# A two-layer hybrid attention trunk: another order of the attention work, and a setup that starts three projection units tile by tile

## The chip, the core and the metric

The kernel runs on one core of one Trainium2 chip. Times are microseconds (us) of the device. The engines of the core are named as in the profile: PE (TensorE, matrix products), ACT (ScalarE), DVE (VectorE), POOL (GpSimd) and SP (SyncE, which issues the DMA transfers). Each engine works off its own list of instructions in order and waits at semaphores for the others.

## The reference, cut to what matters

The input is 256 tokens of 1024 features, in float32. Each of two layers computes the following.

```
mod = silu(c) @ w_ada[l] + b_ada[l]          # shift, scale and gate, twice: 6 x 1024 columns
h = rms_norm(x, gain) * (1 + sc1) + sh1
proj = h @ w_in[l]                           # columns of four head groups, and small ones
A: softmax(q k + t5 bias), twice per head, o = p0 v - lambda p1 v, then a norm per head
B: causal softmax(q k + t5 bias)             # one MoBA block holds all 256 tokens
C: softmax(q k + cf_q - cf_k), cf = cumsum(log_sigmoid(f)); o * sigmoid(gc)
D: an indexer scores the keys, the top 64 per query are kept; latents are normed and projected to q, k, v
x = x + g1 * (concat(A, B, C, D) @ w_out[l])
x = x + g2 * ((silu(conv(gate)) * conv(value)) @ w_down)     # on a second adaLN norm
```

A last RMSNorm gives the output. Group D needs the indexer's choice, group C the forget gate's cumulative sum.

## The kernel before, in words

Activations lie transposed in SBUF, as 8 feature tiles of 128 x 256. Every large product is made of three fp32r products: each float32 operand is split in a high and a low part (`w_hi` by ACT in `split_hi`, `w_lo` by DVE in `split_lo`; `act_hi` by ACT, `act_lo` by DVE), and `product3` (L787 to L789) adds hi x hi, lo x hi and hi x lo. A **unit** is a 1024 x 256 block of weights: 8 tiles `k`, two halves of 3 products each, so 48 products. The input projection has 12 units (`IN_UNITS`). Units 0 to 2 are the "tail": unit 0 the 72 narrow columns (24 products), units 1 and 2 the latents, the gate of C and the forget logits. Units 3 to 11 are q, k, v of groups A, B, C. Units 12 to 15 are the output projection. Three buffers take the weights as they are loaded and split (`RAW` = 3), so unit n is loaded and split only once unit n - 3 has been used.

The adaLN products (`ada`, L801) read float32 weights straight from four further buffers (`direct`). They are made in **pairs** of 256-column blocks into one bank. ACT copies the bank to `ada_row` (`take_rows`, L1198), PE transposes the row (`ada_turn`, L817), and DVE reduces and adds it into `mod` (`take_mod`, L1446 and L1449). The next `ada` waits for that `mod`.

`layer_schedule` is a list of steps that sets the order on every engine at once: PE, ACT, DVE, POOL and SP each walk the same list and issue their own part of each step. So a step that stands behind another in the list stands behind it on each engine that both use. Steps in it: `unit` (i, from tile, to tile), `evac` (ACT copies the finished bank), `split_hi`, `split_lo`, `pair`, `pair_turn`, `latents_norm`, `latents` (the transposes of the normed latents, L1028 and L1033), `latents_up` (L1044), `forget` (the gate's exponential and logarithm on ACT and DVE), `forget_up` (products of the cumulative sum, L1068 to L1077; ACT then writes `own_bias`), `index` (one head of the indexer), `choose` (one of 8 rounds of top-8 on DVE), and for the 20 attention maps (`MAPS`) `scores`, `softmax`, `probs` (transposes), `values` and `heads`. The helper `maps(n)` issues for a stretch: `probs` of the maps scored last, `values` of those turned last, `scores` and `softmax` of the next n. `turn` transposes a group's finished heads (L1112) and splits them into `act_hi` and `act_lo`, which the output units read.

Before layer 0 stands the setup. The eight adaLN units of shift and scale are loaded in their order (pair u holds units u and u + 1), all four pairs are made and turned, then `amplitudes` gives all 8 tiles of `amp`. Only then does `modulated` make the activations, which units 0 and 1 take tile by tile.

Of the kernel before, what the change touches and what calls it, by code (L numbers as in the profile page):

```python
# [58 lines left out]
MAPS = [(0, h, c) for h in range(4) for c in range(2)] + [(g, h, 0) for g in (1, 2, 3) for h in range(4)]  # L59
# [55 lines left out]

def direct_units():


    units = [("ada", 0, u) for u in range(SETUP_ADA)]
# [13 lines left out]
def layer_schedule(l):  # L133
# [7 lines left out]
    turning = []  # L141
# [3 lines left out]

    def next_pair():
        turning.append(late.pop(0))
        s.append(turning[0])

    def turn_pair():  # L150
        if turning:
            s.append(("pair_turn",) + turning.pop()[1:])
# [11 lines left out]
    def maps(n):  # L164

        nonlocal scored, turned
        for m in scored:
            s.append(("probs", m))
# [9 lines left out]
    for k in range(KT):  # L178
        s += [("unit", 0, k, k + 1), ("unit", 1, k, k + 1)]
    s += [("evac", 0), ("evac", 1), ("narrow", 0)]  # L180
    s += early[0:1]
    s += [("split_hi", 3), ("latents_norm", 0), ("split_lo", 3), ("unit", 2, 0, 4)]
    s += [("pair_turn",) + e[1:] for e in early[0:1]] + [("pair_turn",) + p for p in gap[0:1]]
    s += early[1:2]
    s += [("unit", 2, 4, KT), ("evac", 2), ("latents", 0)]
    s += [("pair_turn",) + e[1:] for e in early[1:2]] + [("pair_turn",) + p for p in gap[1:2]]
    s += [("split_hi", 4), ("split_lo", 4)]
    s += [("split_hi", 5), ("split_lo", 5), ("forget", 0)]
    for i in range(3, NI):
        s.append(("unit", i, 0, KT // 2))  # L190
        turn_pair()
        s += [("unit", i, KT // 2, KT), ("evac", i)]
        if i in (5, 7, 9, 11):
            next_pair()
        if i == 3:
            s.append(("latents_up", 0))
        if i == 4:
            s += [("forget_up", 0), ("index", 0), ("index", 1)]
        if i == 5:
            s += [("index", 2), ("index", 3)]  # L200
        s.append(("split_hi", i + RAW))
        if i >= 5:
            maps(2)
        if i != NI - 1:
            s.append(("split_lo", i + RAW))
        if i >= 5:
            s += choose[:2 if i in (6, 7) else 1]
            choose = choose[2 if i in (6, 7) else 1:]
# [26 lines left out]
def trunk(nc, x, c, w_ada, b_ada, norm1_gain, w_in, f_bias, diff_lambda, diff_subln_gain, w_dq_up,  # L235
# [8 lines left out]
    with ExitStack() as ctx:  # L244
# [301 lines left out]
        def _(sp):  # L546
# [83 lines left out]
            for a in range(3, 6):  # L630
                load_direct(a)
# [1105 lines left out]
```

## Time and profile before

| what | us |
|---|---|
| median of 3 runs | 806.14 |
| lowest and highest | 805.44, 811.21 |
| the profiled execution | 809.06 |
| its span, first to last instruction | 807.3 |
| PE busy in it | 749.2 |
| DVE, ACT, POOL busy | 498.9, 395.4, 122.0 |
| mean granted clock of PE | 0.961 |

The span is what the engines' instructions cover; the execution's own time has the ends beside it. A busy PE is one with a matrix product in its pipeline. The granted clock is a share of full rate: 1.00 is the upper, 0.50 the lower level. An engine's pause is given with the instruction on another engine that ended it.

### The profile page before, as it was taken

What the parts mean: (1) busy time and instruction counts of PE and PEld (TensorE: products, weight loads), DVE (VectorE), ACT (ScalarE), POOL (GpSimd) and SP (SyncE); (2) the same over time, 40 slices, a digit from 0 to 9 for tenths busy, and PEclk for the clock granted to TensorE, in tenths of its full rate; (3) what the DMA queues carried; (4) which work ended last, traced back from release to release, by engine and by line L of the source; (5) the groups of instructions that cost most, each with busy time, mean ns of one, the idle gap of its engine ahead of it and who ended that gap; (6) DMA issues with size and microseconds to landing.
All of it is one profiled execution on the core that took longest, in us unless ns stands there. A gap on an engine that the chain in (4) does not pass through costs nothing.

```text
span 807.3 us, 14968 instructions
## 1 busy us (share of the span) xinstructions
PE 749.2 (93%) x6249; PEld 700.9 (87%) x6249; DVE 498.9 (62%) x876; ACT 395.4 (49%) x633; POOL 122.0 (15%) x91
## 2 busy tenths in 40 slices
PE   5788989989997999999999999998999999999996
PEld 2477879968797999999998888887879999999996
DVE  1252467753678697897756536774376667666655
ACT  2252654432463755646444655443356454545442
POOL 1000100030413355554001010003040000000001
PEclk9689999979998999999999999998999999999998
DMA  9999986560455668575855596665044564545511
GB/s 295 337 283 276 297 284 201 183 209 1 157 173 193 195 225 267 202 261 192 275 183 174 183 325 223 209 202 165 1 157 143 177 204 162 204 161 205 162 48 53
DMA packets 139543, 158.37 MB, mean 196 GB/s; under 512 B 4931, under 2 KB 133076, under 8 KB 139476
## 3 DMA queue, kind: packets, MB, share of 16 engines
q1 hardware_dynamic: 139476, 157.41, 60.8%
q8 instruction: 50, 0.82, 0.4%
q14 instruction: 17, 0.14, 0.1%
HBM read 155.76 MB, written 1.64 MB: 195 GB/s over the span
## 4 chain that ended last, share of the span: by engine, by line
PE 78%; DVE 5%; ACT 3%; issue 2%; POOL 0%; DVEq 0%; POOLq 0%; ACTq 0%
PE bank L787 22%; PE bank L788 21%; PE bank L789 21%; PE bank L801 3%; DVE w_lo L1411 2%; PE bank L1090 2%; ACT w_hi L1180 1%; PE bank L1103 1%; PE bank L1102 1%; PE bank L1101 1%; PE bank L817 1%; PE bank L841 1%; PE bank L986 1%; PE bank L984 1%; ACT work L1327 1%
## 5 line engine op out<-in xcount | busy, mean ns | idle before, releaser
L787 PE MATMUL bank<-act_hi,w_hi 128*128 128x256 f32 (+1 forms) x1040 | 301.2, 290 | 9.4 <-DVE work L1669 3.5
L1411 DVE TENSOR_TENSOR w_lo<-raw,w_hi 128x2048 fp32r<-128x2048 f32 (+1 forms) x98 | 234.1, 2390 | 113.3 <-ACT w_hi L1180 113.3
L789 PE MATMUL bank<-act_hi,w_lo 128*128 128x256 f32 (+1 forms) x1040 | 296.9, 285 | 0.0
L788 PE MATMUL bank<-act_lo,w_hi 128*128 128x256 f32 (+1 forms) x1040 | 296.9, 285 | 0.0
L1180 ACT ACTIVATE w_hi<-raw 128x2048 fp32r<-128x2048 f32 (+1 forms) x98 | 184.8, 1889 | 157.1 <-PE bank L789 150.4
L787 PEld LDWEIGHTS bank<-act_hi,w_hi 128*128 128x128 f32 (+1 forms) x1040 | 201.3, 194 | 17.1 <-issue 11.8
L788 PEld LDWEIGHTS bank<-act_lo,w_hi 128*128 128x128 f32 (+1 forms) x1040 | 201.5, 194 | 0.1
L789 PEld LDWEIGHTS bank<-act_hi,w_lo 128*128 128x128 f32 (+1 forms) x1040 | 201.3, 194 | 0.0
L787 PE MATMUL bank<-mlp_hi,w_hi 128*128 128x256 f32 x352 | 101.2, 288 | 7.9 <-DVE mod L1446 4.7
L788 PE MATMUL bank<-mlp_lo,w_hi 128*128 128x256 f32 x352 | 100.8, 286 | 0.0
L789 PE MATMUL bank<-mlp_hi,w_lo 128*128 128x256 f32 x352 | 100.7, 286 | 0.0
L1669 DVE SCALAR_TENSOR_TENSOR work<-bank,vec,work 128x254 f32<-128x254 f32 (+1 forms) x176 | 76.5, 476 | 19.9 <-ACT work L1362 18.3
L787 PEld LDWEIGHTS bank<-mlp_hi,w_hi 128*128 128x128 f32 x352 | 68.8, 196 | 8.6 <-DVE mod L1446 5.1
L788 PEld LDWEIGHTS bank<-mlp_lo,w_hi 128*128 128x128 f32 x352 | 68.8, 195 | 0.0
L789 PEld LDWEIGHTS bank<-mlp_hi,w_lo 128*128 128x128 f32 x352 | 68.8, 195 | 0.0
L724 POOL TENSOR_TENSOR work<-work 128x256 f32<-128x256 f32 x13 | 20.6, 1583 | 315.3 <-ACT work L1186 314.6
L1362 ACT ACTIVATE work<-bank,vec 128x256 f32<-128x256 f32 x88 | 44.1, 551 | 25.2 <-PE bank L789 25.2
L1327 ACT ACTIVATE work<-work,low 128x128 f32<-128x128 f32 x80 | 35.4, 445 | 40.1 <-DVE low L1585 40.1
L801 PE MATMUL bank<-direct,cond 128*32 128x256 f32 x640 | 45.9, 427 | 7.5 <-DMA direct<-in_w_ada 5.7
L787 PE MATMUL bank<-w_hi,act_hi 128*128 128x256 f32 x160 | 47.2, 295 | 0.1
L788 PE MATMUL bank<-w_lo,act_hi 128*128 128x256 f32 x160 | 46.0, 288 | 0.0
L789 PE MATMUL bank<-w_hi,act_lo 128*128 128x256 f32 x160 | 46.0, 287 | 0.0
(179 smaller groups left out, 888.8 us busy)
## 6 DMA issues: line engine op xcount, KB each, us to landing
direct<-in_w_ada SPq DMA_DIRECT2D x48, 1024.0 KB, 10.3
raw<-in_w_ffn_up SPq DMA_DIRECT2D x44, 1024.0 KB, 5.1
raw<-in_w_in SPq DMA_DIRECT2D x22, 1024.0 KB, 6.9
raw<-in_w_ffn_down SPq DMA_DIRECT2D x22, 1024.0 KB, 5.0
raw<-in_w_out SPq DMA_DIRECT2D x8, 1024.0 KB, 5.3
bias<-toeplitz SPq DMA_DIRECT2D x4, 384.0 KB, 10.5
heads_out<-in_x SPq DMA_DIRECT2D x1, 1024.0 KB, 8.7
out<-heads_out SPq DMA_DIRECT2D x2, 512.0 KB, 3.1
```

Of the source, the lines that this page charges most:

```text
L724: nc.gpsimd.tensor_tensor(wide[:, 0, :], wide[:, 0, :], wide[:, k, :], ALU.add).then_inc(pair_summed, 1)
L787: pe.matmul(dst, lh, rh, start=first, stop=False, skip_group_check=check)
L788: pe.matmul(dst, lh, rl, start=False, stop=False, skip_group_check=check)
L789: return pe.matmul(dst, ll, rh, start=False, stop=last, skip_group_check=check)
L801: mm = pe.matmul(pair_bank(l, u)[32 * g:32 * g + 32, half * UC:(half + 1) * UC], cond[:, k, :], w[:, k, :], start=(i == 0), stop=(i == 1))
L817: mm = pe.transpose(pair_bank(l, u)[:, ct * P:(ct + 1) * P], ada_row[:, ct * P:(ct + 1) * P], ident[:, :])
L1090: mm = pe.transpose(bank[4 + n % 2][:, b * P:(b + 1) * P], soft[i % 3][:, b, :], ident[:, :])
L1180: nc.scalar.activation(w_hi[n % RAW][:, 0:KT * width], raw[n % RAW][:, 0:KT * width], ACT.Copy).then_inc(hi_done, 1)
L1327: nc.scalar.activation(part, part, ACT.Exp, bias=low[:, i % 3, t:t + 1], scale=-1.0, accum_out=rsum[:, (i // 4) % 2, t, i % 4:i % 4 + 1]). ...
L1362: nc.scalar.activation(conv[:, which, f, :], bank[which][:, f * SEQ:(f + 1) * SEQ], ACT.Identity, scale=vec[:, l, V_W2 + ch:V_W2 + ch + 1] ...
L1411: nc.vector.tensor_tensor(w_lo[n % RAW][:, s], raw[n % RAW][:, s], w_hi[n % RAW][:, s].bitcast(F32), ALU.subtract).then_inc(lo_done, 1)
L1669: ins = nc.vector.scalar_tensor_tensor(dst, bank[which][:, f * SEQ:(f + 1) * SEQ - lag], vec[:, l, tap + ch:tap + ch + 1], dst, ALU.mult, ...
```

## The change

Four things change.

1. **The setup goes by feature tiles.** A first pair now holds unit u/2 of the shift and unit u/2 + 4 of the scale, so that one pair gives shift and scale of two feature tiles (`pair_units`, `first_mod`). Behind each pair DVE and ACT make those two tiles of the activations, and PE takes units 0 and 1, later unit 2, over them (`first_units`). x and the weights of units 0 and 1 are loaded earlier, unit 3 in the setup. The T5 bucket product moves behind the second pair.
2. **Layer 0 then starts with tiles 6 and 7** of units 0, 1 and 2, and goes on with the first pair and unit 3.
3. **The groups' order is A, B, D, C** in the maps and the output units (`TURNS`, `OUT_K`), with `chosen_bias` of its own for D, made by POOL right behind the last `choose`. Group A's turned heads go to `mlp_hi` and `mlp_lo`.
4. **The attention is spread by half units**: `maps(2)` now stands after half a unit in places where it stood after a whole one. Some buffers of `work` move to `heads_out` and `v_sb`.

```diff
-MAPS = [(0, h, c) for h in range(4) for c in range(2)] + [(g, h, 0) for g in (1, 2, 3) for h in range(4)]
+MAPS = [(0, h, c) for h in range(4) for c in range(2)] + [(g, h, 0) for g in (1, 3, 2) for h in range(4)]
+TURNS = [0, 1, 3, 2]
...
+def pair_units(l, u):
+
+    return (u // 2, u // 2 + SETUP_ADA // 2) if l == 0 and u < SETUP_ADA else (u, u + 1)
...
+    if l == 0:
+        s += [("unit", i, 6, KT) for i in range(3)]
+        s += [("evac", 0), ("evac", 1), ("evac", 2), ("narrow", 0), early[0], ("split_hi", 3), ("latents_norm", 0),
+              ("split_lo", 3), ("split_hi", 4), ("split_lo", 4), ("unit", 3, 0, 4), ("pair_turn",) + early[0][1:],
+              early[1], ("unit", 3, 4, KT), ("evac", 3), ("latents", 0), ("split_hi", 5), ("split_lo", 5), ("forget", 0)]
...
+    split(6)
+    first_half(4)
+    if l == 0:
+        s += [("pair_turn",) + early[1][1:], ("latents_up", 0)]
+        second_half(4)
+        s += [("index", 0), ("index", 1), ("forget_up", 0), ("index", 2), ("index", 3)]
...
+    s.append(("split_hi", 11))
+    maps(2)
+    s.append(("split_lo", 11))
+    choice()
+    first_half(9)
+    pair_turn()
+    second_half(9)
+    s.append(("split_hi", NI))
+    maps(2)
+    s.append(("split_lo", NI))
+    pair()
+    first_half(10)
+    maps(2)
+    second_half(10)
+    s.append(("split_hi", NI + 1))
+    pair_turn()
+    maps(2)
+    s.append(("split_lo", NI + 1))
+    first_half(11)
+    s.append(("turn", 0))
+    maps(2)
+    second_half(11)
+    s += [("split_hi", NI + 2), ("unit", NI, 0, 2), ("turn", 1)]
...
+            ada_half(0, 0, 0, 0)
+            mean_of(0)
+            ada_half(0, 0, 1, 0)
+            spread(0)
+            ada_turn(0, 0)
...
+            first_units(0, 2)
+            ada(0, 2)
+            ada_turn(0, 2)
...
+            first_units(2, 4)
+            ada(0, 4)
+            ada_turn(0, 4)
+            first_units(4, 6)
+            unit_product(0, 2, bank[2], None, 0, 4)
+            ada(0, 6)
+            unit_product(0, 2, bank[2], None, 4, 6)
+            ada_turn(0, 6)
```

In the changed kernel the same instructions carry other line numbers: `product3` L858 to L860, `ada` L872, `ada_turn` L888, `take_rows` L1282, `split_hi` L1264, `probs` L1172.

How the order moves on ACT in layer 0, from the latents' copies to those of `latents_up`. Before, the row copy of the second pair (L1198) follows the latents' copies (L1277, L1279) at once:

```order
L1277 ACTIVATE work<-bank 128x512 [waits latT_ready]
L1279 ACTIVATE kiT<-bank 128x256
L1198 ACTIVATE ada_row<-bank 128x512 [waits ada_turned,direct_used]
L1180 ACTIVATE w_hi<-raw 128x2048 [waits unit_used,raw_in1]
L1180 ACTIVATE w_hi<-raw 128x2048 [waits unit_used,raw_in2]
L1295 ACTIVATE fz<-fz 128x8 [waits fz_ready]
L1296 ACTIVATE tail<-tail 128x2x256
L1299 ACT_TABLE_LOAD
L1299 ACTIVATE fz<-fz,one 128x8 [waits fe_ready]
```

Now, with the row copy as L1282:

```order
L1366 ACTIVATE heads_out<-bank 128x512 [waits latT_ready]
L1368 ACTIVATE kiT<-bank 128x256
L1264 ACTIVATE w_hi<-raw 128x2048 [waits unit_used,raw_in2]
L1384 ACTIVATE fz<-fz 128x8 [waits fz_ready]
L1385 ACTIVATE tail<-tail 128x2x256
L1388 ACT_TABLE_LOAD
L1388 ACTIVATE fz<-fz,one 128x8 [waits fe_ready]
L1264 ACTIVATE w_hi<-raw 128x2048 [waits unit_used,raw_in0]
L1282 ACTIVATE ada_row<-bank 128x512 [waits ada_turned,direct_used]
```

The second pair's row copy has moved behind the forget gate and two `split_hi`; on PE its transposes (L888) stand ahead of `latents_up`.

On ACT in both layers, around the fourth pair of a layer (pair 16), behind the exponentials of maps 14 and 15 (L1416), now:

```order
L1416 ACTIVATE work,rsum<-work,low 128x256 [waits low_ready]
L1357 ACTIVATE qkT<-bank 128x512 [waits unit_used]
L1264 ACTIVATE w_hi<-raw 128x2048 [waits unit_used,raw_in1]
L1282 ACTIVATE ada_row<-bank 128x512 [waits ada_turned,direct_used]
L1426 ACTIVATE work<-bank 128x384 [waits pv_ready,t_ready]
```

Before, a row copy of this kind stood directly behind exponentials and ahead of the evacuation of a unit:

```order
L1327 ACTIVATE work,rsum<-work,low 128x256 [waits low_ready]
L1198 ACTIVATE ada_row<-bank 128x512 [waits ada_turned,direct_used]
L1268 ACTIVATE qkT<-bank 128x512 [waits unit_used]
L1180 ACTIVATE w_hi<-raw 128x2048 [waits unit_used,raw_in1]
L1337 ACTIVATE work<-bank 128x384 [waits pv_ready,t_ready]
```

The copy now follows unit 10's evacuation (L1357) and the split of unit 13's weights (L1264).

## Rows read from the trace of the kernel before

**Rows 1.** The page, busy time of each engine, with its share of the span

```profile
PE 749.2 (93%) x6249; PEld 700.9 (87%) x6249; DVE 498.9 (62%) x876; ACT 395.4 (49%) x633; POOL 122.0 (15%) x91
```

**Rows 2.** Waits of PE, 0 to 260 us: total, times, longest

```profile
PE bank L817 <- ACT ada_row L1198: 4.9, 4, 1.5
...
PE bank L1090 <- DVE act_lo L1641: 2.6, 2, 1.5
...
PE bank L787 <- DVE w_lo L1411: 1.6, 1, 1.6
PE bank L1076 <- ACT v_sb L1291: 1.4, 1, 1.4
PE bank L801 <- DVE mod L1446: 1.2, 1, 1.2
PE bank L1112 <- DVE heads_out L1618: 0.8, 1, 0.8
...
PE bank L1112 <- DVE heads_out L1636: 0.6, 1, 0.6
PE bank L1090 <- ACT work L1327: 0.6, 1, 0.6
PE bank L984 <- ACT work L1305: 0.6, 1, 0.6
```

**Rows 3.** Busy time by stretch: length, five engines, then PEclk, DMA share, GB/s

```profile
160.00:180.00 20.00, 16.23 (x115) 13.22 (x116) 11.44 (x36) 8.99 (x24) 6.53 (x8) 0.74 0.59 186
300.00:400.00 100.00, 100.00 (x837) 100.00 (x836) 78.72 (x76) 58.12 (x74) 42.74 (x17) 1.00 0.70 233
540.00:560.00 20.00, 16.24 (x126) 13.23 (x118) 11.72 (x36) 8.93 (x24) 6.53 (x8) 0.83 0.65 209
20.00:40.00 20.00, 14.52 (x112) 8.46 (x112) 5.11 (x15) 5.53 (x10) 0.71 (x1) 0.61 1.10 339
```

**Rows 4.** Timeline of PE in the setup: start, duration, instruction, pause ahead of it

```profile
13.97 2.40 PE L945 MATMUL bank<-ident,heads_out 128*128 128x128 f32 x10 [0.50 <-DMA heads_out<-in_x]
...
38.55 1.08 PE L801 MATMUL bank<-direct,cond 128*32 128x256 f32 x8 [1.08 <-DMA direct<-in_w_ada]
...
45.80 0.46 PE L787 MATMUL bank<-act_hi,w_hi 128*72 128x256 f32 x1 [1.82 <-DVE act_lo L1426]
...
57.15 1.93 PE L801 MATMUL bank<-direct,cond 128*32 128x256 f32 x32
...
68.59 0.38 PE L1028 MATMUL bank<-ident,work 128*128 128x128 f32 x2
```

**Rows 5.** Timeline of ACT and DVE in the setup

```profile
15.92 3.25 ACT L1186 ACTIVATE work<-xT 128x256 f32<-128x256 f32 x8 [1.58 <-DVE xT L1473]
...
43.05 0.17 DVE L1446 TENSOR_REDUCE mod<-bank 128x4 f32<-128x16 f32 x1 [1.06 <-PE bank L817]
...
44.11 0.87 DVE L1430 SCALAR_TENSOR_TENSOR work<-xT,amp,bank 128x256 f32<-128x256 f32 x2 [0.42 <-PE bank L863]
```

**Rows 6.** Timeline of DVE: norm of the latents and unit 3's `split_lo`

```profile
58.06 0.29 DVE L1516 CUSTOM_DVE_ANT_0 work<-tail 128x128 f32<-128x128 f32 x1 [3.41 <-ACT tail L1252]
...
61.33 2.28 DVE L1411 TENSOR_TENSOR w_lo<-raw,w_hi 128x2048 fp32r<-128x2048 f32 x1
```

**Rows 7.** Timeline of ACT: a row copy, `split_hi` 5, the forget gate's logarithm

```profile
70.20 0.60 ACT L1198 ACTIVATE ada_row<-bank 128x512 f32<-128x512 f32 x1
...
79.20 1.91 ACT L1180 ACTIVATE w_hi<-raw 128x2048 fp32r<-128x2048 f32 x1 [6.60 <-DMA raw<-in_w_in]
...
85.88 0.30 ACT L1299 ACTIVATE fz<-fz,one 128x8 f32<-128x8 f32 x1
```

**Rows 8.** Timeline of PE and ACT: last forget product, two relus

```profile
92.83 0.38 PE L1077 MATMUL bank<-upto,work 128*128 128x128 f32 x2
...
95.73 0.92 ACT L1305 ACTIVATE work<-bank 128x384 f32<-128x384 f32 x2
```

**Rows 9.** Timeline of PE and ACT: scores 10 and 11, end of their exponentials

```profile
153.45 0.60 PE L986 MATMUL bank<-qkT 64*128 64x256 f32 x4
...
158.62 0.18 ACT L1327 ACTIVATION_READ_ACCUMULATOR work<-work,low 128x1 f32 x1
```

More of the change, by code:

```diff
@@ L166, in maps @@
         nonlocal scored, turned
-        for m in scored:
-            s.append(("probs", m))
+        s.extend(("probs", m) for m in scored)
         values(turned)
@@ L176, in maps @@
             s.append(("softmax", m))
[L178 to L186, printed above, removed]
@@ L187, in layer_schedule, with split @@
-    s += [("split_hi", 4), ("split_lo", 4)]
-    s += [("split_hi", 5), ("split_lo", 5), ("forget", 0)]
-    for i in range(3, NI):
-        s.append(("unit", i, 0, KT // 2))
[L191 to L208, printed above, removed]
+    def split(i):
+        s.extend([("split_hi", i), ("split_lo", i)])
@@ new lines, in choice, with pair, pair_turn @@
+    def choice():
+        s.append(choose.pop(0))
+    def pair():
+        s.append(late[0])
+    def pair_turn():
+        s.append(("pair_turn",) + late.pop(0)[1:])
+    if l == 0:
[3 more added lines that the diff above has]
+              early[1], ("unit", 3, 4, KT), ("evac", 3), ("latents", 0), ("split_hi", 5), ("split_lo", 5), ("forget", 0)]
+    else:
+        for k in range(KT):
+            s += [("unit", 0, k, k + 1), ("unit", 1, k, k + 1)]
+        s += [("evac", 0), ("evac", 1), ("narrow", 0)]
+        s += [("split_hi", 3), ("latents_norm", 0), ("split_lo", 3), ("unit", 2, 0, 4)]
+        s += [("pair_turn",) + p for p in gap[0:1]]
+        s += [("unit", 2, 4, KT), ("evac", 2), ("latents", 0)]
+        s += [("pair_turn",) + p for p in gap[1:2]]
+        s += [("split_hi", 4), ("split_lo", 4)]
+        s += [("split_hi", 5), ("split_lo", 5), ("forget", 0)]
+        s += [("unit", 3, 0, KT), ("evac", 3), ("latents_up", 0)]
@@ new lines, in layer_schedule @@
+    s += [("probs", m) for m in scored]
+    s += [("split_lo", NI + 2), ("unit", NI + 1, 0, 2), ("turn", 2)]
+    values(turned)
+    s.append(("unit", NI, 2, 4))
+    values(scored)
+    pair()
+    s += [("unit", NI + 1, 2, 4), ("unit", NI, 4, 6)]
+    pair_turn()
+    s += [("turn", 3), ("unit", NI + 1, 4, 6), ("unit", NI + 2, 0, 3)]
+    assert not late and not choose and at[0] == NM
+    for i, k0 in ((NI, 6), (NI + 1, 6), (NI + 2, 3), (NI + 3, 0)):
+        s.append(("unit", i, k0, KT))
@@ L894, in unit_product @@
                 token_rows = i < NI and IN_UNITS[i][0] in ("tail", "v")
-                for k in range(k0, k1):
+                out = NI <= i < NI + NO
+                for at in range(k0, k1):
+                    k = OUT_K[at] if out else at
+                    hi, lo = heads_act(k) if out else (act_hi[:, k, :], act_lo[:, k, :])
                     for t in range(2):
```

257 lines of the change are left out of this document (149 added, 108 removed).

## The prediction

> **What bounds the kernel now.** I read the engines' busy time first, then TensorE's waits, then the clock, then the timelines of the two places that the change rewrites. TensorE (PE) is busy 93% of the span [rows 1], and in the MLP it never pauses: 837 products in 100 us [rows 3], 0.12 us each. So a change of order can only touch PE's pauses and the time in which its clock is at the lower of its two levels (1.2 and 2.4 GHz). Pauses sit in the setup and in each layer's attention. In the first 260 us PE waits 4.9 us for copies of `ada_row`, of which 1.5 is at the second pair's turn of layer 0 and 1.5 behind the first softmax; 1.4 for `v_sb`; 0.6 for the indexer's relu; at the end of attention 2.6 + 0.8 + 0.6 + 0.6 = 4.6 us; and 1.6 for the last output unit's `w_lo` [rows 2]. Layer 1 repeats the attention pauses. The clock row is 0.74 in 160 to 180 us and 0.83 in 540 to 560 us, so 20 x 0.26 = 5.2 and 20 x 0.17 = 3.4 us of full rate are missing there, some of it while PE waited [rows 3]; I count 4.3 and 3.0.
>
> Prices used below: half a unit (24 products) 3.0 us [rows 3], an ada pair 1.9 us [rows 4], a copy of `ada_row` 0.6, `split_hi` of a unit 1.9 [rows 7], `split_lo` 2.3 [rows 6].
>
> **A. Setup: when are units 0, 1 and 2 done?** Before, unit 1 ended at 57.1 and unit 2 at 68.6 [rows 4]. That stretch also did two ada pairs (3.9), one turn (0.6), one wait for `mod` (1.2) and the narrow transposes (0.3); without them it would end at 62.7, the mark to beat.
> Now: x is issued second, but the first rows stand behind one ada unit, 1 MiB, about 3 us at 339 GB/s [rows 3]. The x transposes, at 13.97 before [rows 4] with two such units ahead, start near 12.3 (bounds 11 and 14). The squares end 5.2 us after that start [rows 4, 5], at 17.5; the means take about 2.5, the root and its spread 1.7, the turn and the constant rows 1.5: 22.9. ScalarE then copies `vec` (0.6) and splits units 0 and 1 (2.5) before the first two `act_hi` (0.9), VectorE follows with 3.0 us of `split_lo`: both units can be multiplied from about 30 on. From there PE has 120 products (14.3), three pairs (5.8), three turns (1.5) and the bucket product (about 0.9): 22.5 us. Between them stand waits that nothing fills. From the reduction of `mod` at 43.05 and `wide` at 44.11 to the first product at 45.80 [rows 4, 5], one tile pair costs 0.1 + 0.7 + 1.7 = 2.5 us behind its turn: in part covered for the second pair (1.4 left), bare for the third (2.5, with 0.7 for the row copy ahead of it) and the fourth (2.5). Unit 2's `w_lo` is queued behind the third pair on both engines: 1.9. Sum 9.0. With 2.6 us because the first products run at the lower clock, 30.3 + 22.5 + 9.0 + 2.6 = 64.4. These pauses should cost the clock again; I take 2.5 us: 67. **A = +4.2**, bounds 0 and +8.
>
> **B. Layer 0, from there to the end of the forget products.** Two waits are long, and both follow from the queues' order.
> First, unit 2 used to run under the norm of the latents and the splits of unit 3. Now only the narrow transposes (0.3) and a pair (1.9) stand ahead of unit 3. VectorE needs 58.06 to 63.6 for the norm and `split_lo` [rows 6], 5.6 us, and starts about 1.1 us after the units: 6.7 - 2.2 = 4.5 us of waiting.
> Second, PE runs half of unit 4 (3.0) and then the turn of the second pair. ScalarE reaches that row copy only behind the latents' copies (1.0), `split_hi` 5, the forget gate and `split_hi` 6. From the start of `split_hi` 5 to the gate's logarithm took 79.20 to 86.18 = 7.0 us [rows 7], since VectorE's `split_lo` 5 is inside. So 1.0 + 7.0 + 1.9 + 0.6 = 10.5, less 3.0: 7.4 us of waiting. Then `latents_up` waits for `mod`, which VectorE takes behind `split_lo` 6: 1.3 more. With 0.4 for the same reason at the first pair the waits are 13.6 us. Before they were 1.2 + 1.5 + 1.4 = 4.0 [rows 2]. ScalarE's wait for the load ahead of 79.20 [rows 7] will go, which shortens nothing, since the chain is counted from its start. Clock: two falls at about 2 us, against about 1.7 before: +2.3. **B = +12**, bounds +9 and +14.
>
> **C. Attention, in each layer.** MAPS, `choose` and the splits keep their work; I walked PE, ScalarE and VectorE in parallel from the forget products (mark 0).
> - Index products 2 and 3 come straight behind the forget products and their relus behind eight `own_bias` copies. Before, forget ended at 93.2 and the relus came at 95.73 to 96.6 under a unit [rows 8]. Now the scores wait 2.6 us (before 0.6).
> - The turn of pair 14 stands a half unit behind scores 10. Those scores ended at 154.05, their exponentials, behind `heads` and `subln`, at 158.8 [rows 9]; the row copy adds 0.6, PE has 3.0: 2.35 us of wait. The old wait of 1.5 behind the first softmax goes.
> - The turn of pair 16 stands directly behind unit 10, but its copy behind unit 10's evacuation and `split_hi` 13: 0.5 + 1.9 + 0.6 + 0.1 = 3.1.
> - `heads` of quad 0 delays one softmax: 0.6. The turns of groups A and B hold `probs` 17 and 19 through copy and subtraction: 1.1 and 1.3. D, C and the last output units are covered, also the 1.6 us for `w_lo`.
> Waits now 11.0, before 0.6 + 1.5 + 4.6 + 1.6 = 8.3: +2.7. Clock: 2.6, 2.35 and 3.1 us of pause are each between the 1.6 us that left it up and the 4.6 us stretch of pauses that brought it down; I take about 5 us in each layer against 4.3 and 3.0. **C = +3.4 and +4.7.** GpSimd now adds `chosen_bias` at once behind the last `choose`, two softmaxes ahead of its use: nothing.
>
> On that clock the rows at 160 to 180 us show a fall with pauses of 0.6, 0.6 and 1.5 us close together, and none is seen for the single 1.6 us. The Trainium skill (TensorE: Matmul & The Clock Gate, "HAM oscillation — how this bites in real kernels") tells that a pause returns the array to half rate and that each restart pays the warm-up anew, so gaps are to be closed rather than scattered. By that rule this change, which trades one bad stretch for several pauses, is the fourth case below.
>
> **Sum.** 4.2 + 12 + 3.4 + 4.7 = 24.3 on the profiled execution's 809.1: 833.4. That execution stands 2.9 us above the median of the runs, 806.1, so the forecast for the median is **830**.
>
> **The cases.**
> 1. As summed, 822 to 838: chance 0.58.
> 2. The clock holds. A at 0, B's waits 9.6 less the 1.7 of clock lost there before, C's +2.7 in each layer with 4.3 and 3.0 won back: 7.9 + 2.7 - 4.3 + 2.7 - 3.0 = 6.0, near 812. For it: the 1.6 us pause without a fall. Against: pauses of 4.5 and 7.4 us. Chance 0.17, half of it within 1%.
> 3. **The other side: the setup is bound by loads alone.** The last ada unit came at 38.55 [rows 4]; a unit more stands ahead of it, so 41. If the splits and products of units 0 to 2 all fit before, only a half product (1.0), a turn (1.1), the tile chain (2.5) and the last 30 products (3.6) follow: about 50 instead of 62.7, so -12.7. With case 2's B and attention: -12.7 + 7.9 - 1.6 - 0.3 = -6.7, 799 (793 to 804). It decides at the end of unit 2: below about 56.7, with the clock held, the kernel is faster. Against: ScalarE and VectorE between 23 and 30, and four serial tile chains. Chance 0.09.
> 4. Every pause of 2 us or more brings the clock down, at 2 to 3 us each: eleven of them, 27 us instead of the 16 counted: 838 to 845. Chance 0.12.
> 5. The work moved does not matter, waits are only renamed: 806. Chance 0.04.
>
> **Numbers.** 830; the range 811 to 841 leaves out case 3, case 5 and the top of case 4. A measurement of this kernel can tell about 1% (8 us) from no change. Faster by over 1% is the lower half of case 3: 0.05. Within 1% are its upper half, case 5 and half of case 2: 0.16. Slower by over 1%: 0.79.
>
> **What would show it.** In the profile after: PE's first dense product near 28 to 30 and the end of unit 2 near 67; waits of about 4.5 us for `w_lo` of unit 3 and of about 7 us for `ada_row` ahead of `latents_up`, the longest of the run; waits for `ada_row` of 2 to 3 us twice in each layer's attention; the tail's old waits for `act_lo` shortened to about 1.2. The prediction fails if ScalarE reaches the second pair's row copy within 4 us of the latents' transposes, if unit 2 ends before 60, or if PEclk in the attention is at full rate throughout.

## The result, and the profile after

The changed kernel takes **837.5 us** (median of 4 runs, 836.6 to 839.7) against 808.4 us for the kernel before on the same chip (4 runs, 805.4 to 811.2): a ratio of 1.036, 95% interval 1.031 to 1.042. It is slower by 29 us. The profiled execution took 838.4 us with a span of 836.7; the one of before has a span of 807.3, so the spans differ by 29.4 us, and that is the number taken apart below.

The page after, busy time of each engine; it answers to [rows 1]:

```profile
PE 755.7 (90%) x6249; PEld 709.0 (85%) x6249; DVE 497.8 (59%) x879; ACT 395.8 (47%) x633; POOL 115.9 (14%) x91
```

PE has as many instructions as before and is busy 6.5 us longer, while its mean granted clock went from 0.961 to 0.944, so I put the 6.5 us down to the clock; the other 22.9 of the 29.4 us are pauses.

Waits of PE, 0 to 290 us of the kernel after (total, times, longest); they answer to [rows 2]:

```profile
PE bank L888 <- ACT ada_row L1282: 14.0, 5, 7.2
PE bank L858 <- DVE w_lo L1501: 12.7, 4, 5.1
...
PE bank L858 <- DVE act_lo L1516: 6.7, 3, 2.5
...
PE bank L1066 <- ACT heads_out L1394: 2.3, 1, 2.3
...
PE bank L1172 <- DVE act_lo L1743: 1.5, 1, 1.5
PE bank L1172 <- DVE mlp_lo L1743: 1.1, 1, 1.1
PE bank L1126 <- issue: 0.9, 1, 0.9
```

Waits for `ada_row` went from 4.9 to 14.0 us, those for `w_lo` from 1.6 to 12.7. The tail's waits for the split of turned heads stay as they were: before 1.5 and 1.1 us, both for `act_lo` (2.6 in [rows 2]), now 1.5 for `act_lo` and 1.1 for `mlp_lo`. What went from the end of attention are the four shorter ones, for `heads_out`, `low` and the exponentials (2.4 us in all), and the 1.6 for the last output unit's `w_lo`.

Busy time by stretch, kernel after, columns as in [rows 3]:

```profile
180.00:200.00 20.00, 15.94 (x99) 14.40 (x98) 7.54 (x25) 7.70 (x21) 0.00 (x0) 0.74 0.39 129
300.00:400.00 100.00, 100.00 (x838) 100.00 (x837) 83.43 (x76) 58.44 (x74) 49.05 (x20) 1.00 0.73 242
560.00:580.00 20.00, 17.03 (x125) 15.17 (x114) 7.32 (x29) 7.92 (x24) 0.00 (x0) 0.79 0.61 195
```

The MLP's order is untouched (838 products in 100 us, before 837). The granted clock of the attention's bad stretches is 0.74 and 0.79.

Timeline of PE after (start, duration, instruction, pause ahead of it), the main pauses that the change made in the head and the attention of layer 0:

```profile
74.87 0.55 PE L858 MATMUL bank<-act_hi,w_hi 128*128 128x256 f32 x1 [4.67 <-DVE w_lo L1501]
...
96.77 1.12 PE L888 MATMUL bank<-ident,ada_row 128*128 128x128 f32 x4 [7.24 <-ACT ada_row L1282]
98.81 1.19 PE L1126 MATMUL bank<-heads_out,direct 128*128 128x256 f32 x2 [0.93 <-issue]
...
115.35 0.75 PE L1066 MATMUL bank<-qkT 32*128 32x128 f32 x3 [2.26 <-ACT heads_out L1394]
...
165.08 0.91 PE L888 MATMUL bank<-ident,ada_row 128*128 128x128 f32 x4 [2.24 <-ACT ada_row L1282]
...
186.69 1.11 PE L888 MATMUL bank<-ident,ada_row 128*128 128x128 f32 x4 [2.97 <-ACT ada_row L1282]
```

To see what stands ahead of the longest one, take ScalarE's timeline up to the copy that releases it:

```profile
86.70 0.60 ACT L1366 ACTIVATE heads_out<-bank 128x512 f32<-128x512 f32 x1
87.19 0.38 ACT L1368 ACTIVATE kiT<-bank 128x256 f32<-128x256 f32 x1
87.45 1.92 ACT L1264 ACTIVATE w_hi<-raw 128x2048 fp32r<-128x2048 f32 x1
92.09 0.21 ACT L1384 ACTIVATE fz<-fz 128x8 f32<-128x8 f32 x1 [2.72 <-DVE fz L1640]
92.20 0.61 ACT L1385 ACTIVATE tail<-tail 128x512 f32<-128x512 f32 x1
92.83 1.28 ACT L1388 ACT_TABLE_LOAD   x1
94.13 0.30 ACT L1388 ACTIVATE fz<-fz,one 128x8 f32<-128x8 f32 x1
94.33 1.89 ACT L1264 ACTIVATE w_hi<-raw 128x2048 fp32r<-128x2048 f32 x1
96.14 0.58 ACT L1282 ACTIVATE ada_row<-bank 128x512 f32<-128x512 f32 x1
```

A copy of 0.58 us, whose bank has been full since 83, stands behind two splits, a wait for VectorE and the table load. Nothing in that list is needed by the turn.

**Where the time lies.** Each kernel's span is cut at four kinds of marks on PE: the narrow transposes (end of the setup), the last forget product of a layer, and the first product of the means of squares ahead of the MLP and of layer 1. "Idle" is the length less PE's busy time. The head of a layer is what lies between the setup (or the MLP before) and the last forget product. One shift of work is in these columns: the kernel before has all four heads' index products behind that mark, the changed one has two of them ahead of it (0.9 us), e5 and b1 to b5 all four (1.7 us). So much has moved from each "att." into the head before it. The experiments' rows are read from their profiled executions.

```
             setup  head 0  att. 0  MLP 0  head 1  att. 1  rest   span   idle in att. 0, 1
before        56.9    36.3   121.4  214.4    44.1   120.3  213.9  807.3   8.7   8.7
after         68.0    44.2   124.5  214.7    46.6   124.4  214.2  836.7  10.3  10.3
e1            68.8    35.0   123.1  214.2    45.2   123.0  214.2  823.5  10.3  10.3
e2            66.0    43.6   121.5  214.8    46.6   120.2  214.0  826.7  10.3  10.3
e3            68.2    44.2   113.0  213.3    48.2   114.3  213.9  815.2   5.1   5.1
e4            53.4    43.2   124.5  214.6    46.6   124.5  214.1  820.9  10.3  10.3
f1            69.1    44.0   118.7  214.0    46.6   120.2  213.9  826.5   5.2   5.2
s1            52.5    56.4   120.2  214.7    46.6   124.5  214.2  829.0  10.3  10.3
e5            66.3    46.1   116.1  214.7    47.6   120.0  215.7  826.6   7.5   7.2
b1            54.9    48.3   109.0  214.5    46.2   110.6  214.0  797.6   2.2   2.3
b2            68.5    40.3   110.6  214.6    46.2   109.1  215.6  804.9   2.2   2.3
b3            56.7    40.2   107.6  214.3    47.1   107.6  214.1  787.5   2.2   2.2
b4            54.0    42.1   110.6  213.1    49.3   107.6  215.6  792.4   2.2   2.3
```

### The profile page after: what moved, and what is told of

It is laid out like the page before. It is cut to its first block and busy times, and to the rows that moved or that the text cites. A ratio compares the mean times of both kernels' runs of the same rounds, so it can differ in the third digit from the quotient of the medians.

```text
span 836.7 us, 15015 instructions
## 1 busy us (share of the span) xinstructions
PE 755.7 (90%) x6249; PEld 709.0 (85%) x6249; DVE 497.8 (59%) x879; ACT 395.8 (47%) x633; POOL 115.9 (14%) x91
## 5 line engine op out<-in xcount | busy, mean ns | idle before, releaser
L858 PE MATMUL bank<-act_hi,w_hi 128*128 128x256 f32 (+1 forms) x1008 | 292.2, 290 | 20.0 <-DVE w_lo L1501 9.7
L859 PE MATMUL bank<-act_lo,w_hi 128*128 128x256 f32 (+1 forms) x1008 | 287.8, 286 | 0.0
L860 PE MATMUL bank<-act_hi,w_lo 128*128 128x256 f32 (+1 forms) x1008 | 287.6, 285 | 0.0
L1264 ACT ACTIVATE w_hi<-raw 128x2048 fp32r<-128x2048 f32 (+1 forms) x98 | 184.7, 1889 | 149.7 <-PE bank L860 149.4
L858 PEld LDWEIGHTS bank<-act_hi,w_hi 128*128 128x128 f32 (+1 forms) x1008 | 195.1, 194 | 29.9 <-issue 25.8
L859 PEld LDWEIGHTS bank<-act_lo,w_hi 128*128 128x128 f32 (+1 forms) x1008 | 195.2, 194 | 0.1
L860 PEld LDWEIGHTS bank<-act_hi,w_lo 128*128 128x128 f32 (+1 forms) x1008 | 195.1, 194 | 0.0
L858 PE MATMUL bank<-mlp_hi,w_hi 128*128 128x256 f32 x384 | 110.1, 287 | 9.2 <-DVE mod L1536 6.0
L859 PE MATMUL bank<-mlp_lo,w_hi 128*128 128x256 f32 x384 | 109.5, 285 | 0.0
L860 PE MATMUL bank<-mlp_hi,w_lo 128*128 128x256 f32 x384 | 109.4, 285 | 0.0
L858 PEld LDWEIGHTS bank<-mlp_hi,w_hi 128*128 128x128 f32 x384 | 74.6, 194 | 9.9 <-DVE mod L1536 6.4
L860 PEld LDWEIGHTS bank<-mlp_hi,w_lo 128*128 128x128 f32 x384 | 74.5, 194 | 0.0
L1452 ACT ACTIVATE work<-bank,vec 128x256 f32<-128x256 f32 x88 | 44.2, 552 | 26.2 <-PE bank L860 26.2
L858 PE MATMUL bank<-w_hi,act_hi 128*128 128x256 f32 x160 | 50.6, 316 | 2.9 <-DVE w_lo L1501 2.9
L1416 ACT ACTIVATE work<-work,low 128x128 f32<-128x128 f32 x80 | 35.4, 445 | 35.6 <-DVE low L1687 35.6
L779 POOL TENSOR_TENSOR direct<-direct 128x1024 f32<-128x1024 f32 (+1 forms) x16 | 44.6, 2785 | 31.6 <-ACT direct L1290 30.7
L860 PE MATMUL bank<-w_hi,act_lo 128*128 128x256 f32 x160 | 48.7, 304 | 0.0
```

Source lines behind the costliest of these rows:

```text
L779: nc.gpsimd.tensor_tensor(w[:, 0:m], w[:, 0:m], w[:, m:2 * m], ALU.add).then_inc(ada_added, 1)
L858: pe.matmul(dst, lh, rh, start=first, stop=False, skip_group_check=check)
L859: pe.matmul(dst, lh, rl, start=False, stop=False, skip_group_check=check)
L860: return pe.matmul(dst, ll, rh, start=False, stop=last, skip_group_check=check)
L1264: nc.scalar.activation(w_hi[n % RAW][:, 0:KT * width], raw[n % RAW][:, 0:KT * width], ACT.Copy).then_inc(hi_done, 1)
L1416: nc.scalar.activation(part, part, ACT.Exp, bias=low[:, i % 3, t:t + 1], scale=-1.0, accum_out=rsum[:, (i // 4) % 2, t, i % 4:i % 4 + 1]). ...
```

## The experiments

All are edits of the changed kernel unless said otherwise; each ratio is to the kernel before on the same chip, with its 95% interval. The changed kernel itself ran only in the first group, and the experiments in four later ones, each on a chip of its own. The kernel before had medians of 807.3 to 809.1 us in all five groups, so a difference from 837.5 is good to about 2 us.

### e4: the setup and the head of before, the changed attention

```diff
-(pairs by feature tiles; units 0, 1, 2 tile by tile between them)
+(setup, queue of loads and schedule up to `latents_up` as in before.py)
```

> The setup and the head of layer 0 are those of the kernel before (pairs of neighbouring ada units, units 0 and 1 tile by tile, unit 2 under the norm of the latents); the attention from unit 4 on is the changed one. My theory: setup (+5.4) and layer 0 up to the forget products (+12.7) carry 18 us of the loss and the attention the rest. Expected 818 us, between 815 and 822: the forget products of layer 0 end within 1 us of 93, the wait of 7.2 us for ada_row and the wait of 4.7 us for w_lo are gone, and the two turns in each layer's attention (2.2 and 3.0 us) are still there. Rival, the half-unit order of the attention loses it all and the setup only shows it: 833 us or more. Rival, the attention costs nothing by itself and suffers from the late setup: 808 us.

Measured 821.1 us, ratio to before 1.014 [1.010, 1.018]. Setup and head together take 96.6 us against 112.2 after and 93.2 before: **15.7 us of the loss lie in the setup and the head of layer 0**, and both attentions stay at 124.5. Both rivals fall, since the time is neither 833 nor 808, and the theory's 815 to 822 holds. One of its signs does not: the forget products end at 96.6 us, 3.4 later than before, and not within 1 us of 93. The head alone is 43.2 us for 36.3 (the setup came out 3.5 shorter). The index products now stand half a unit earlier and wait 7.4 us for ScalarE's copies of `latents_up`, while ScalarE had waited 7.8 us for a load of weights. So the half-unit order has a price of its own there too.

### e1: the turn of the second pair directly behind the latents

```diff
-... ("latents", 0), ("split_hi", 5) ...   first_half(4); ("pair_turn", 0, 10); ("latents_up", 0)
+... ("latents", 0), ("pair_turn", 0, 10), ("split_hi", 5) ...   first_half(4); ("latents_up", 0)
```

> Only the turn of layer 0's second pair moves: directly behind the latents' transposes instead of behind the first half of unit 4. My theory (the copy of ada_row stood in ScalarE's queue behind two splits and the forget gate): the wait falls from 7.2 + 0.9 us to about 1.6 us, and about 1 us of clock comes back, so 829 to 831 us against 837.5. Rival, the wait is only renamed, since TensorE then comes earlier to the next operand that is late (w_lo of unit 4 or 5, or the latents' products): 835 to 838 us, and the profile shows a new wait of several us between the latents and the index products.

Measured 823.8 us, ratio to before 1.018 [1.014, 1.022], 13.7 us less than the changed kernel. PE's pause at that turn:

```profile
88.77 0.65 PE L888 MATMUL bank<-ident,ada_row 128*128 128x128 f32 x4 [1.45 <-ACT ada_row L1282]
```

It is 1.45 us instead of 7.24 + 0.93. The head shrank by 9.2 us: 6.7 of waits less a new one of 0.8 for `v_sb`, the rest clock. Another 1.4 us came back in each of att. 0, head 1 and att. 1, where nothing had moved. The queue explanation holds. The time is 5 us below the expected 829 to 831, by what the clock did in the head (3.2 us where 1 was expected) and later (4.2).

### e2: unit 3 split first

```diff
-("evac", 0), ("evac", 1), ("evac", 2), ("narrow", 0), pair 8, ("split_hi", 3), ("latents_norm", 0), ("split_lo", 3)
+("evac", 0), ("split_hi", 3), ("split_lo", 3), ("evac", 1), ("evac", 2), ("narrow", 0), pair 8, ("latents_norm", 0)
```

> Only the order of layer 0's first steps changes: ScalarE splits unit 3 directly behind the first evacuation, and VectorE takes its low half ahead of the norm of the latents. My theory: w_lo of unit 3 is ready within 0.5 us of the time at which TensorE wants it, so the wait of 4.7 us goes, about 832 us. Rival, the norm is then late for the latents' transposes and the wait reappears there: 836 us or more, with a wait for latn of 3 us or more.

Measured 828.7 us, ratio 1.024 [1.021, 1.028]. The time fell more than the theory said, but not for its reason. The wait for `w_lo` is gone, and PE's timeline shows what stands in its place:

```profile
73.67 1.38 PE L872 MATMUL bank<-direct,cond 128*32 128x256 f32 x16 [1.98 <-DMA direct<-in_w_ada]
...
77.24 1.94 PE L872 MATMUL bank<-direct,cond 128*32 128x256 f32 x16 [2.19 <-DMA direct<-in_w_ada]
```

4.17 us for loads, where 4.67 us for `w_lo` were saved. The head shrank by 0.6 us. Another 2.0 us are in the setup and 7.2 in the two attentions, where nothing was moved and the pauses are equal to those of the kernel after. Without the table by stretch this would have passed for a confirmation.

### e3: the two late pair turns of each attention

```diff
 second_half(8):  ("unit", 8, 4, 8)
+                 ("pair_turn", l, 14)
                  ("evac", 8)
-first_half(9); ("pair_turn", l, 14); second_half(9)
+first_half(9); second_half(9)
-first_half(10); maps(2); second_half(10); ("split_hi", 13); ("pair_turn", l, 16)
+first_half(10); ("pair_turn", l, 16); maps(2); second_half(10); ("split_hi", 13)
```

> Only the turns of the second and third late pair of each layer move: the second directly behind unit 8, ahead of its evacuation and split, and the third directly behind the first half of unit 10, ahead of the softmaxes and the split. My theory: the four waits for ada_row of 2.2, 3.0, 2.3 and 3.0 us shrink to 0.5 or less each, and 1 to 2 us of clock come back in each layer: 824 to 828 us. Rival, ScalarE is the bound in that stretch and the wait moves to the next probabilities: 834 to 838 us. Rival on the clock, only the pauses count and the clock does not come back: 828 to 829 us with PEclk still at 0.74 and 0.79 in the two slices.

Measured 816.0 us (10 runs), ratio 1.010 [1.006, 1.013]: **21.5 us less than the changed kernel**, for two steps moved in each layer. The wait for `ada_row` is gone at all four places, and no new one appears: in both attentions idle fell from 10.3 to 5.1 us. They became 11.5 and 10.1 us shorter, so about half of the gain is clock. My expectation of 824 to 828 had only 1 to 2 us of clock in each layer.

### f1: the same pauses, but busy

```diff
 def ada_turn(l, u):
+    if u in (14, 16):
+        b, i, n = (0, 8, 5) if u == 14 else (1, 9, 7)
+        pe.wait_ge(in_read, NI * l + i + 1)
+        for _ in range(n):
+            pe.matmul(bank[b][:, 0:SEQ], ident[:, :], upto[:, :], start=True, stop=True)
     pe.wait_ge(ada_rows, pair_no[(l, u)] + 1)
```

> The changed kernel with its order as it is, and throwaway products of ident and upto (5 and 7, each 128x128 by 128x256, into the unit bank that is free) ahead of the two turns in each layer's attention, so that TensorE computes while it would wait for ada_row. Nothing arrives earlier. Theory, the clock falls because TensorE pauses there: each layer keeps its length of waits but loses about 2 us to the clock instead of 8.8, so 824 to 828 us against 837.5, and PEclk is 1.00 where it was 0.84 and 0.91. Rival, the clock follows something else (the lower share of dense products, the other engines' load): 837 to 840 us with PEclk as before, and the gain of the earlier turns came from unseen waits.

Measured 828.3 us, ratio 1.026 [1.021, 1.031], 9.2 us less than without the extra work. The throwaway products take 2.32 and 3.19 us where PE had paused 2.24 and 2.97, so the turns come no earlier relative to their copies. Busy time by stretch of the first 100 us of layer 0's attention (length, PE busy, PEclk, DMA share, GB/s), first after, then f1:

```profile
112.00:132.00 20.00, 17.74 (x150) 0.91 0.59 183
132.00:152.00 20.00, 19.76 (x172) 1.00 0.57 187
152.00:172.00 20.00, 17.76 (x155) 0.91 0.42 138
172.00:192.00 20.00, 17.03 (x141) 0.85 0.71 231
192.00:212.00 20.00, 17.42 (x133) 0.90 0.00 1
```

```profile
113.00:133.00 20.00, 17.75 (x149) 0.91 0.59 185
133.00:153.00 20.00, 19.75 (x171) 1.00 0.56 185
153.00:173.00 20.00, 19.93 (x186) 1.00 0.44 140
173.00:193.00 20.00, 20.00 (x172) 1.00 0.72 230
193.00:213.00 20.00, 17.42 (x164) 1.00 0.03 7
```

The last three rows read 0.91, 0.85, 0.90 with pauses and 1.00 with busy ones. The attention is 5.8 us shorter in layer 0 and 4.2 in layer 1, for two pauses in each: **the pauses bring the clock down.** The first row is 0.91 in both, behind the wait of 2.26 us for the relu, which f1 left alone. The other runs bear the cause out, but they give no fixed price. Six kernels keep both pauses (after, e1, e2, e4, s1, e5). In each of their twelve attentions the clock falls around one or both, and from 48 to 84 us behind the forget mark, which covers both turns, between 1.7 and 6.8 us of full rate are missing (6.8 in both layers of the changed kernel). In f1, e3 and b1 to b5, where the two are filled or gone, nothing is missing at the two turns. Since equal pauses cost 1.7 in one layer and 6.8 in another, f1's 5.8 and 4.2 us show that the pauses are the cause, not what one of them costs.

### s1: the setup one pair ahead

```diff
-first_units(0, 2); ada(0, 2); ada_turn(0, 2); bucket product; first_units(2, 4); ada(0, 4); ada_turn(0, 4)
-first_units(4, 6); unit 2 0:4; ada(0, 6); unit 2 4:6; ada_turn(0, 6)
+ada(0, 2); ada_turn(0, 2); first_units(0, 2); bucket product; ada(0, 4); ada_turn(0, 4); first_units(2, 4)
+unit 2 0:4; ada(0, 6); ada_turn(0, 6); first_units(4, 6); unit 2 4:6
```

> Only the setup changes: each ada pair and its turn stand one pair of tiles ahead of the products that need them, and unit 2 is split ahead of the third pair's row copy. Theory (the setup's loss is the serial chain of row copy, mod, wide, act_lo behind each turn, 2.5 us three times, and w_lo of unit 2): units 0 to 2 end at 54 to 57 us instead of 68.1, 825 us. Rival, the loads bound it: TensorE then waits for w_ada and in layer 0 for raw of units 4 and 5, the units end after 62, or what is won there is lost again before the forget products: 832 us or more.

Measured 832.7 us, ratio 1.032 [1.027, 1.037]. The units end at 52.5 us, 15.5 earlier, and then the head takes 56.4 us instead of 44.2. PE's timeline in the head shows why:

```profile
59.28 0.55 PE L858 MATMUL bank<-act_hi,w_hi 128*128 128x256 f32 x1 [3.04 <-DVE w_lo L1501]
73.84 1.93 PE L872 MATMUL bank<-direct,cond 128*32 128x256 f32 x16 [8.13 <-DMA direct<-in_w_ada]
76.85 1.94 PE L872 MATMUL bank<-direct,cond 128*32 128x256 f32 x16 [1.08 <-DMA direct<-in_w_ada]
94.29 1.11 PE L888 MATMUL bank<-ident,ada_row 128*128 128x128 f32 x4 [7.24 <-ACT ada_row L1282]
```

PE idles 21.9 us there instead of 13.2, above all for the load of the second late pair. Of the 15.5 us won at the first mark 3.4 are left at the second. The theory holds for the setup alone, where the units ended even before the expected 54 to 57. For the time the rival (loads) is the right one: the gain is lost again before the forget products, and the median of 832.7 is near its 832.

### e5: index and tail

```diff
-("index", 0), ("index", 1), ("forget_up", 0), ("index", 2), ("index", 3)
+("index", 0), ("index", 1), ("index", 2), ("index", 3), ("forget_up", 0)
-first_half(11); ("turn", 0); maps(2); second_half(11); ("split_hi", 14); ("unit", 12, 0, 2); ("turn", 1); probs
+("turn", 0); first_half(11); maps(2); ("unit", 11, 4, 8); ("turn", 1); ("evac", 11); ("unit", 12, 0, 2); probs; ("split_hi", 14)
```

> Two small moves in both layers: index products 2 and 3 ahead of the forget products, and the turns of groups A and B half a unit earlier (A ahead of unit 11, B directly behind it, with the split of the third output unit behind the probabilities). Theory: the waits of 2.3, 1.1 and 1.5 us in each layer fall below 0.6 each, so 830 us, and by what the clock then does 827 to 832. Rival, the split that is moved back is late for the third output unit, or the own_bias copies hold the first softmax: 836 us or more, with a wait for w_lo or for soft.

Measured 828.4 us, ratio 1.026 [1.022, 1.031], within the expectation. Idle in the attentions fell by 2.8 and 3.1 us: the waits of 2.3 and 1.5 us went and that of 1.1 fell to 0.3 and nothing. In their place `probs` waits in both layers 2.0 us in all for ScalarE's exponentials (longest 1.4), where it had waited 0.2, so the sign "below 0.6 each" held only in part. The waits for `w_lo` stay at 12.7 us in all, as after, so no split came late.

### b1 and b2: all edits, with and without the setup one

b1 is e1 + e2 + e3 + e5 + s1, b2 is e1 + e2 + e3 + e5:

```diff
 b2: e1, e2, e3, e5
+b1: the same with the setup order of s1
```

> All edits together: early turn of the second pair, unit 3 split first, the two pair turns in each attention, index and tail moves, and the setup one pair ahead. Theory (the changed order is sound and its loss is in the places of a few small steps): the single gains of 13.7, 8.9 and 21.5 us hold, less what they share of the clock, plus some 15 from setup, index and tail: 785 us, between 777 and 795, below the kernel before. Rival, the loads or ScalarE and VectorE become the bound once PE's pauses go: 800 us or more, with waits for raw or w_ada of several us in the first 110 us.

> All edits together except the setup one (pairs one ahead). In b1 units 0 to 2 ended at 54.9 us, but up to the forget products 103.2 us had passed, with waits of 5.4, 6.8 and 1.1 us behind late loads. Theory (these first 100 us are bound by the loads, so the early setup gives nothing): the forget products end at 102 to 105 us here too and the median stays within 4 us of b1's 800.6. Rival, the early setup was worth its 13 us: 810 us or more. Rival, it is harmful, since TensorE runs into the queue and pauses longer: 792 us or less.

b1: 800.6 us, ratio 0.992 [0.989, 0.995]; b2: 805.3 us, 0.995 [0.992, 0.998]. Both are a little faster than the kernel before. The attention is now 109 to 111 us long with 2.2 us of idle, but setup and head together take 103.2 us in b1 and 108.8 in b2, against 93.2 before. The single gains did not add up to 785: b1 lies outside 777 to 795, and its rival names what is there, 800 us or more with waits of 5.4 and 6.8 us at late loads before 78 us. The early setup won 13.6 us at its own mark and 5.6 at the end of the head: my theory for b2 (nothing) is refuted and so is its rival (all of it).

### b4: b1 with the bias transfers later in SyncE's queue

```diff
-sp.wait_ge(diag_ready, 1); sp.dma_start(toeplitz, ...)      # ahead of the loads of pair 8 and unit 4
-if (l, e[1]) == (0, 4): load_bias()
+if (l, e[1]) == (0, 5): load_bias()                          # and the two steps above first in it
```

> b1 with one more move, on the DMA queue of SyncE: the transfer of the bias diagonals through DRAM and the four bias loads (which wait for ScalarE's copy of the diagonals) stand behind the load of unit 5 instead of ahead of the loads of the second late pair and of unit 4. Theory (what b1 lost after its early setup is queue order: loads that stand behind a step that waits and behind slow small packets): the waits of 5.4, 6.8 and 1.1 us before 78 us shrink to 4 us together, the forget products end at 93 to 96 us instead of 103.2, 792 us. Rival (the bytes bound it): the same waits in other places, 798 to 803 us. Rival, the bias is then late for the first softmax or for own_bias: a new wait near 100 us, 800 us or more.

Measured 795.0 us, ratio 0.984 [0.981, 0.987], against 800.6 (0.992) for b1. PE's longest pauses in the head of b1, and then of b4:

```profile
66.48 1.11 PE L888 MATMUL bank<-ident,ada_row 128*128 128x128 f32 x4 [5.43 <-ACT ada_row L1282]
74.41 1.93 PE L872 MATMUL bank<-direct,cond 128*32 128x256 f32 x16 [6.82 <-DMA direct<-in_w_ada]
77.42 1.93 PE L872 MATMUL bank<-direct,cond 128*32 128x256 f32 x16 [1.07 <-DMA direct<-in_w_ada]
```

```profile
61.41 1.93 PE L872 MATMUL bank<-direct,cond 128*32 128x256 f32 x32 [1.78 <-DVE mod L1536]
68.52 0.66 PE L888 MATMUL bank<-ident,ada_row 128*128 128x128 f32 x4 [1.45 <-ACT ada_row L1282]
85.63 0.81 PE L1141 MATMUL bank<-kiT,qiT 64*128 64x128 f32 x4 [7.27 <-ACT v_sb L1380]
```

The 13.3 us of waits up to 78 us are down to 1.8 (the 1.45 at the second pair's turn is in both, in b1 at 86 us), and the forget products end at 96.1 instead of 103.2. So what b1 lost in the head was in large part the order of loads in SyncE's queue, as the theory says; that the same holds for s1, whose longest wait is at the same load, was not run. But a new wait of 7.3 us stands at the index products, where ScalarE is held 6.4 us by the load of unit 6, now behind the bias. So part of the wait has moved on along the queue. The edit moves two things at once, the step that waits for ScalarE (0.8 us in b1's queue) and the bias transfers; the last section looks at the transfers. Whether the bytes alone would allow an earlier end was not tried.

### b3 and b5: before's setup, the changed attention with its steps placed

The kernel of e4 with the edits of e3 and e5, and all index products behind the whole of unit 4:

```diff
-first_half(4); ("index", 0), ("index", 1); second_half(4); ("forget_up", 0), ("index", 2), ("index", 3)
+first_half(4); second_half(4); ("index", 0), ("index", 1), ("index", 2), ("index", 3), ("forget_up", 0)
```

> The setup and the head of layer 0 are those of the kernel before; of the change the attention stays, with the two pair turns and the tail moved as in e3 and e5, and all four index products stand behind the whole of unit 4, ahead of the forget products. Theory (the changed attention order is the better one once its small copies are placed, and the setup of before is the better one): before's 93 us up to the forget products and some 110 us of attention in each layer instead of 121 and 120, so 807.3 - 11.5 - 10 = 786 us, 782 to 792, below both kernels. Rival, the attention's gain hangs on the late start (loads that are ahead by then): 800 us or more with waits for raw or w_ada in the attention.

> The kernel of b3_old_setup_new_attention once more with five rounds, since its four times lay between 789.3 and 800.0 us. Theory: the clock's share differs from execution to execution while the waits stay, so the median is 792 to 798 us and the profile shows the same waits and a sum of clock losses that differs by some us from b3's. Rival, 789 us is the kernel's own time and b3's other runs were disturbed: 788 to 791 us.

b3: 796.1 us, ratio 0.984 [0.978, 0.990]. b5, the same kernel: 798.1 us, 0.988 [0.984, 0.992]. **It beats both kernels**, by 9 to 13 us the one before, and b4 is as good within what these runs can tell. The expected 782 to 792 us holds for the profiled execution and not for the median, and b5's rival (789 us is the kernel's own time) is refuted. Each attention takes 107.6 us in b3, 13 to 14 less than before, with a clock of 1.00 from the forget products to the means; 1.7 us of that is the index products, now ahead of the mark. The head is 3.9 us longer than before's. The profiled executions are the shortest of their groups (789.3 and 792.6 of runs up to 800.8). PE's waits are nearly the same in both profiles, and b5's sum by stretch differs only in the head (41.9 for 40.2) and att. 0 (109.1 for 107.6), in steps of the clock. What makes the other runs up to 8 us longer was not seen in a profile.

## Why the prediction was right

It forecast 830 and slower with a chance of 0.79; 837.5 is inside its range of 811 to 841. Its sum was 24.3 against the 29.4 measured between the spans. The parts below leave out the 0.9 us of index products that crossed the forget mark: in the table the head and setup together grew by 19.0 us (5.4 + 12.7 + 0.9) and the attentions by 3.1 and 4.1.

- **A, setup: +4.2, measured +5.4** (units 0 to 2 end at 68.1, mark 62.7). The second dense unit started at 29.84 where the working said 30, and behind it the waits were 0.8 + 1.7 + 0.8 + 2.5 + 1.7 + 2.5, together 9.9 us where it said 9.0. s1, which takes the chain behind each turn off PE's path, has 9.4 us less of idle in the setup.
- **B, head of layer 0: +12, measured +12.7.** Idle grew by 9.2 us where 9.6 was said, and the clock took the other 3.5 where 2.3 was said. The wait for unit 3's `w_lo` was 4.67 (4.5 said), that for the second pair's row 7.24 (7.4), `mod` ahead of `latents_up` 0.93 (1.3), the first pair 0.33 (0.4). e1 confirms the longest one as queue order. e2 shows that the first was not a loss by itself: behind it stood a load of nearly the same length.
- **C, attention: +3.4 and +4.7, measured +4.0 and +5.0.** Waits 2.26, 2.24, 2.97, 1.09 and 1.50, where 2.6, 2.35, 3.1, 1.1 and 1.3 were said; `heads` delayed nothing to speak of (0.24 for 0.6). In all 10.3 us for 11.0. The waits are each right within 0.4 us, but the totals came near partly by luck, since two errors are opposed. Before had 8.7 us of waits and not 8.3, so pauses grew by 1.6 us in each layer and not by 2.7. And the clock was mis-sized: the rows miss 8.5 us of full rate in each attention where I counted 5 (part of it under pauses, where it costs nothing), so it cost 2.4 and 3.4 us more than before, where the sum has 0.7 and 2.0. f1 confirms that two of the pauses bring it down.
- **Not in the sum:** 1.6 us at the start of layer 1, where the clock is 0.91 for 20 us right behind the MLP although PE does not pause more than before there, and 0.7 in MLP and rest.
- **The signs.** The longest wait of the run is not the 7.24 us for `ada_row` but 7.95 us at 10.7 us for the small rows of the setup (`v_sb`), which stand behind larger loads; the sum had no such term, and x was nevertheless turned at 11.1 us, before the 12.3 that it used. The tail's waits for the split of turned heads were to shorten to about 1.2 us; they are 1.5 and 1.1 as before. The other signs are as said.

**The rivals.** Case 2 (the clock holds) is refuted by the rows (0.74 and 0.79 in the attentions). Case 3 (the setup bound by loads alone, faster) is the one most worth looking at, since s1 built it: the units then did end at 52.5 us, below the 56.7 from which it was to decide, and the kernel was still slower than before. What failed in it is the step that carried the gain on: the loads that are not needed by 52 us are needed by 75. Case 4 (every pause of 2 us or more brings the clock down, at 2 to 3 us each) gave 838 to 845 and the run lies just below. In the attention, with three such pauses in each layer, it was nearer than my first case: 6 to 9 us by it, 8.5 in the rows, 5 by my sum. The Trainium skill (TensorE: Matmul & The Clock Gate, "HAM oscillation — how this bites in real kernels") describes such repeated falls; f1 agrees with it (0.91, 0.85 and 0.90 with pauses, 1.00 without), and the twelve attentions above show that there is no fixed price per pause.

Case 5 (waits only renamed) is true of one step, e2's.

## What to carry to other kernels

In a schedule that several engines share as one list, a step's place is a place in every queue: before moving a small copy, write down what each engine does ahead of it, because a copy of 0.6 us behind two splits held PE for 7.2 us, and moving it won 13.7 us in e1, of which 9.2 in its own stretch. Two steps moved in each layer decided here between 1% and 3.6% slower, and the same half-unit order of the attention with its steps placed, on before's setup, is 1.2 to 1.6% faster than the kernel before. And cut the span at fixed marks for every experiment: e2's time seemed to confirm a theory that its stretches refute, and of s1's gain of 15.5 us all but 3.4 was gone 56 us later.

## What the runs showed of the hardware that I had not expected

**Equal pauses, different clock.** In the attention of layer 0 the kernels after and e2 have the same pauses, 2.26, 0.24, 2.24, 2.97, 1.09 and 1.50 us (1.49 in e2), from the same instructions. The stretch takes 124.5 us in one and 121.5 in the other; in layer 1, 124.4 and 120.2. e2's rows, layer 1 (those of after are like its layer 0 above):

```profile
492.00:512.00 20.00, 17.73 (x148) 0.91 0.63 195
512.00:532.00 20.00, 19.76 (x169) 1.00 0.59 194
532.00:552.00 20.00, 17.76 (x154) 0.91 0.41 133
552.00:572.00 20.00, 17.03 (x161) 1.00 0.75 237
572.00:592.00 20.00, 17.42 (x157) 1.00 0.00 1
```

The two kernels ran in different groups and may have had different chips, but the chip is not the reason: e4 ran on e2's chip with the same pauses and took 124.5 us in both layers. And in s1 both lengths stand in one execution (layer 0, then layer 1; the fourth number is the granted clock):

```profile
108.90:229.10 120.20, 109.92 (x958) 0.97 0.54 173
490.40:614.80 124.40, 114.08 (x956) 0.93 0.53 168
```

The pauses and the steps around them are the same. So the clock's answer to a pause depends on something besides the pause and the order around it; that it is the time at which the pause falls is my guess, which no run tests. For reading results it means that an edit in one place can move the time of another by 3 to 4 us in a layer with nothing changed there, and repeatably: the medians of these two kernels came with runs within 3.1 and 1.0 us.

**A full DMA share with little more than half the bytes.** In b1 the DMA engines are at a share of 1.12 from 60 to 70 us, while the bias is loaded from its copy in DRAM, and carry 193 GB/s; from 70 to 80 us it is 345 GB/s at 1.07:

```profile
60.00:70.00 10.00, 2.16 (x13) 0.81 1.12 193
70.00:80.00 10.00, 4.51 (x35) 0.50 1.07 345
```

The b4 theory called this small packets, and the trace does not bear that out: almost all packets are of 1024 bytes in both stretches, those of the weights too. What differs is the time of one, 93 to 97 ns from 60 to 70 us and 50 ns from 70 to 80. Before, after, b3 and b4 show the same where their bias loads run, 67 to 104 ns on average in stretches of 5 us, for packets that take about 50 otherwise. Why these loads are slow stays open. A full DMA row is no proof that the bytes are the bound; b4 moved these transfers, with the step that waits ahead of them, behind the urgent loads, and the kernel gained 5.7 us.
